# Decoder block on 8 cores: the squared-ReLU MLP in two passes of 1024 tokens, its weights cast from float32 as they are loaded, and attention moved to other stages

**Trace summary.** The page is one execution under the profiler, slowest core; times in us unless marked ns, Lnnn a source line. Parts: engine busy times, 40 slices in busy tenths (PEclk is TensorE's granted clock), DMA queues, the critical chain, the costliest instruction groups (busy, mean ns, idle before and its releaser), DMA issues.

```text
span 3398.7 us, 47085 instructions; the slowest of 8 cores (3366.3 to 3398.7 us)
## 1 busy us (share of the span) xinstructions
PE 3115.4 (92%) x14957; PEld 1463.0 (43%) x14957; DVE 1443.6 (42%) x2743; ACT 873.4 (26%) x1387; POOL 1049.7 (31%) x1021
## 2 busy tenths in 40 slices
PE   3779999799887888899999999999999999999997
PEld 2434545344333333344444444444444444444443
DVE  2223223466788433333335555323666643312212
ACT  2121220231111412132123444212454531200101
POOL 2142330350001423232224666231777742200002
PEclk8889999899999989899999999999999999999998
DMA  7579986566449799897366553437555443534442
GB/s 168 124 125 158 184 165 123 120 140 106 109 116 231 162 184 191 188 174 236 149 211 199 171 171 141 176 149 234 192 152 162 153 174 149 198 149 154 159 158 100
DMA packets 91598, 552.62 MB, mean 163 GB/s; under 512 B 9568, under 2 KB 32224, under 8 KB 60896
## 3 DMA queue, kind: packets, MB, share of 16 engines
q1 hardware_dynamic: 66528, 432.14, 39.6%
q0 software_dynamic: 5760, 96.51, 19.2%
q10 hardware_dynamic: 19072, 20.97, 1.9%
HBM read 605.13 MB, written 116.46 MB: 212 GB/s over the span
## 4 chain that ended last, share of the span: by engine, by line
PE 72%; DMA 13%; DVE 7%; issue 3%; POOL 3%; ACT 1%; SPq 1%; DVEq 0%; POOLq 0%; ACTq 0%
PE ps L930 24%; PE ps L941 24%; PE ps L699 8%; DMA wring<-wb_ff 6%; DMA xq<-x_own 4%; PE ps L756 3%; PE ps L745 3%; PE ps L841 3%; PE ps L844 3%; PE ps L671 2%; POOL sxacc L1553 1%; POOL sxacc L1555 1%; DMA xq<-x_ext 1%; PE ps L686 1%; DMA Vs<-vst 1%
## 5 line engine op out<-in xcount | busy, mean ns | idle before, releaser
L941 PE MATMUL ps<-aT,wring 128*128 128x512 bf16 x4096 | 946.8, 381 | 3.8 <-DVE X L1427 3.8
L930 PE MATMUL ps<-h2T,wring 128*128 128x512 bf16 x4096 | 932.3, 381 | 0.0
L1588 POOL TENSOR_TENSOR acc<-acc,Pb 128x512 f32<-128x512 f32 (+3 forms) x576 | 573.8, 996 | 459.5 <-ACT Pb L1054 430.7
L941 PEld LDWEIGHTS ps<-aT,wring 128*128 128x128 bf16 x4096 | 401.4, 98 | 479.6 <-issue 17.3
L930 PEld LDWEIGHTS ps<-h2T,wring 128*128 128x128 bf16 x4096 | 401.4, 98 | 476.9 <-issue 12.0
L1054 ACT ACTIVATE Pb<-Tx,NEGF 128x512 bf16<-128x512 f32 (+3 forms) x576 | 384.4, 668 | 639.7 <-DVE Tx L1263 328.9
L1263 DVE SCALAR_TENSOR_TENSOR Tx<-ps,Fq 128x512 f32<-128x512 f32 (+3 forms) x576 | 358.1, 622 | 400.4 <-PE ps L745 356.6
L699 PE MATMUL ps<-hT,W 128*128 128x512 bf16 x2048 | 471.2, 387 | 1.0 <-ACT vst L992 1.0
L1500 DVE SCALAR_TENSOR_TENSOR ps<-ps,R 128x512 f32<-128x512 f32 x256 | 178.8, 698 | 415.0 <-PE ps L930 411.4
L1504 DVE TENSOR_TENSOR X<-X,ps 128x512 f32<-128x512 f32 x256 | 175.6, 686 | 399.7 <-PE ps L941 398.9
L1161 ACT ACTIVATE aT<-ps 128x512 bf16<-128x512 f32 x256 | 152.4, 595 | 654.3 <-DVE ps L1500 654.1
(11 more groups left out here) (148 smaller groups left out, 1979.8 us busy)
## 6 DMA issues: line engine op xcount, KB each, us to landing
wring<-wb_ff SPq DMA_DIRECT2D x128, 2048.0 KB, 9.0
wb_ff<-w_ff POOLq DMA_DIRECT2D x32, 2048.0 KB, 23.2
wring<-wb_out SPq DMA_DIRECT2D x16, 2048.0 KB, 8.4
KV<-KTs SPq DMA_DIRECT2D x80, 256.0 KB, 5.7
KV<-Vs SPq DMA_DIRECT2D x80, 256.0 KB, 7.6
xq<-x_ext SPq DMA_DIRECT2D x16, 1024.0 KB, 12.7
W<-w_in POOLq DMA_DIRECT2D x8, 2048.0 KB, 16.7
xq<-x_own SPq DMA_DIRECT2D x16, 1024.0 KB, 23.0
```

Source lines behind the costliest of these rows:

```text
L930: ins = e.matmul(ps[PS_FF[m % 3]][:], lhsT=slot[:, c, j * 128:(j + 1) * 128], rhs=h2T[:, c, :], start=(c == 0), stop=(c == 15))
L941: ins = e.matmul(ps[PS_FF[m % 3]][:], lhsT=slot[:, c, j * 128:(j + 1) * 128], rhs=aT[:, c, :], start=(c == 0), stop=(c == 15))
L1588: e.tensor_tensor(out=a[:, c0:512], in0=a[:, c0:512], in1=Pb[i % 4][:, 0:N], op=ALU.add).then_inc(s_acc, 1)
```

**Old kernel.**

| | before |
|---|---|
| runs | 3407.19 us median of 3 (3393.55, 3407.19, 3549.32) |
| profiled execution | span 3398.7 us on its slowest core (cores 3366.3 to 3398.7 us) |
| TensorE matmul busy | 3115.4 us, 92% |
| VectorE, ScalarE, GpSimd busy | 1443.6 us (42%), 873.4 us (26%), 1049.7 us (31%) |
| mean granted TensorE clock, that core | 0.963 |
| chain that ended last | PE 72%, DMA 13%, DVE 7%, issue 3%, POOL 3% |
| HBM read, written | 605.13 MB, 116.46 MB |

**Computes.**

```python
D_MODEL, BATCH, SEQ, D_FF, N_ATTN_HEADS, HEAD_DIM = 2048, 4, 4096, 8192, 8, 128
h = rmsnorm(x, norm_mix_g)
z = h @ w_in                                   # q, k, v, forget gates, zu, zv
attn = forgetting_attention(q, k, v, log_f)    # causal, 8 heads of 128
gm = chunked_spatial_gating(zu, zv, ...)       # gMLP, chunks of 128 tokens
merged = concat([rmsnorm(attn), rmsnorm(gm)])
x = x + merged @ w_out                         # 2048 x 2048
a = relu(rmsnorm(x, norm_ffn_g) @ w_ff1)       # 2048 x 8192
x = x + (a * a) @ w_ff2                        # 8192 x 2048
return rmsnorm(x, norm_final_g)
```

**Modification.** The MLP runs in two passes of two tiles (1024 tokens). It walks the hidden features in 8 blocks of 1024; each loaded weight block serves both tiles. The bfloat16 copies of w_ff1 and w_ff2 are gone: GpSimd starts DMAs that cast float32 weights straight into the ring (three buffers of 1 MB in bfloat16, 64 pieces a pass). Only w_out is still cast to DRAM, in 8 pieces. Attention of tiles 0 and 1 (192 items) stands beside the query projection, from its group 9 on (before: 64 items from group 5 on), that of tiles 2 and 3 (448 items) beside the first pass; the second pass has none. K and V have 3 buffers instead of 6 there. A second-layer group is 8 matmuls instead of 16, so that there are twice as many additions to X. The output projections of tiles 0 and 1 precede pass 0, those of tiles 2 and 3 precede pass 1. Normalised attention tiles 0 to 2 go through DRAM.

```diff
-NFG = DFF // 2048
+NFG = DFF // 1024
+NP = NCH // 2
-    w_ff1_d = din("w_ff1", [4 * NFG, 128, KC, 512])
-    w_ff2_d = din("w_ff2", [4 * NFG, 128, KC, 512])
+    w_ff1_d = din("w_ff1", [4 * NFG, 128, KC, 256])
+    w_ff2_d = din("w_ff2", [NDG * NFG, 128, 8, 512])
...
-    wring = [at(oH[i], "wring%d" % i, [128, 16, 512], BF16) for i in range(3)]
+    wring = [at(oH[0] + i * 8 * KB, "wring%d" % i, [128, 16, 256], BF16) for i in range(3)]
+    wring2 = [at(oH[0] + i * 8 * KB, "wringb%d" % i, [128, 8, 512], BF16) for i in range(3)]
...
-    for pi in range(NPG):
-        for t in range(NCH):
-            for j in range(4):
-                then_use("q", t, pi, j, (2, 3, 4))
+    q_order = [(pi, t, j) for pi, t in ((0, 0), (1, 0), (0, 1), (1, 1), (0, 2), (0, 3), (1, 2), (1, 3)) for j in range(4)]
+    for pi, t, j in q_order:
+        then_use("q", t, pi, j, (2, 3, 4))
...
-    FILL = 8
-    q_steps = [[] for _ in range(5)] + spread(30, 12) + [[]] + spread(34, 12) + [[], []]
+    Q_LEAD = 9
+    q_steps = [[] for _ in range(Q_LEAD)] + spread(64, 7) + spread(128, 15) + [[]]
+    M_LEAD, M_TAIL = 4, 216
+    m_steps = [[] for _ in range(M_LEAD)] + spread(first[4] - first[2], M_TAIL - 1 - M_LEAD) + [[] for _ in range(32 * NFG - M_TAIL + 1)]
...
         @block.tensor
+                for fg in range(NFG):
+                    for n in range(16):
+                        pc, hf, j = n // 4, n // 2 % 2, n % 2
+                        piece = p_f1(p, fg, pc)
+                        un = 32 * fg + n
+                        if n % 4 == 0:
+                            e.wait_ge(s_wf[piece % 3], 16 * loads_through(piece))
+                        bank_emptied(m_f1(p, fg, n) - 3)
...
+                            ins = e.matmul(ps[PS_FF[m_f1(p, fg, n) % 3]][:], lhsT=wring[piece % 3][:, c, j * 128:(j + 1) * 128],
+                                           rhs=h2T[hf][:, c, :], start=(c == 0), stop=(c == 15))
...
+                        for c in range(8):
...
+                            ins = e.matmul(ps[PS_FF[m % 3]][:], lhsT=wring2[piece % 3][:, c, j * 128:(j + 1) * 128],
+                                           rhs=aT[:, hf, c, :], start=(c == 0), stop=(c == 7))
...
         @block.gpsimd
-            def cast_next():
-                name = cast_order[n_cast[0]]
-                n_cast[0] += 1
-                e.dma_start(out=pieces[name][0][:], in_=pieces[name][1]).then_inc(s_cast[name], 16)
+            def cast_next():
+                i = n_cast[0]
+                n_cast[0] += 1
+                if i < 8:
+                    e.dma_start(out=w_out_b[i], in_=w_out_d[i]).then_inc(s_cast[i], 16)
+
+            def load_ff(piece):
+                e.wait_ge(s_g, groups_through(piece - 3))
...
+                if r < 4:
+                    e.dma_start(out=wring[piece % 3][:], in_=w_ff1_d[4 * fg + r]).then_inc(s_wf[piece % 3], 16)
                 else:
+                    e.dma_start(out=wring2[piece % 3][:], in_=w_ff2_d[NDG * fg + r % 4]).then_inc(s_wf[piece % 3], 16)
...
+                        if n % 4 == 0 or last and n >= 16 and n % 2 == 0:
+                            piece = PIECES * p + 16 + 8 * fg + (n // 4 if n < 16 or not last else 4 + (n - 16) // 2)
+                            if piece + 2 < (PIECES * (p + 1) if p == 0 else N_PIECES):
+                                load_ff(piece + 2)
```

More of the change, by code:

```diff
@@ L121, in build @@
         proj_src[name] = w_in_d[i]
[L124 to L141, removed]
@@ L144, in build @@
[L144 to L163, removed]
+    PIECES = 16 + 8 * NFG
+    N_PIECES = NP * PIECES + 4
@@ new lines, in build, with is_out, loads_through, halves_in_turn @@
+    GROUPS = 32 + 48 * NFG
+    def is_out(piece):
+        return piece < NP * PIECES and piece % PIECES < 16
+    def loads_through(piece):
+        return sum(k % 3 == piece % 3 and is_out(k) == is_out(piece) for k in range(piece + 1))
+    def halves_in_turn(p, fg):
+        return p == NP - 1 and fg == NFG - 1
+    def p_out(t, k):
+        return PIECES * (t // 2) + 8 * (t % 2) + k // 2
+    def p_f1(p, fg, pc):
+        return PIECES * p + 16 + 8 * fg + pc
+    def p_f2(p, fg, k, hf):
+        return PIECES * p + 16 + 8 * fg + 4 + k // 4 + (4 * hf if halves_in_turn(p, fg) else 0)
@@ new lines, in build @@
+    Qm = [A.alloc("Qm%d" % i, [128, 512], BF16) for i in range(2)]
+    Pm = [A.alloc("Pm%d" % i, [128, 512], BF16) for i in range(4)]
+    Fm = [A.alloc("Fm%d" % i, [128, 512], F32) for i in range(2)]
+    accm = [A.alloc("accm%d" % i, [128, 512], F32) for i in range(2)]
+    hlm = A.alloc("hlm", [128, 2, 512], BF16)
+    Lm = A.alloc("Lm", [128, 512], F32)
+    anm_6 = A.alloc("anm6", [128, 512], F32)
+    anm_7 = A.alloc("anm7", [128, 512], F32)
+    assert A.off == oM[2]
+    mTs = at(oM[2], "mTs", [128, NH, 512], BF16)
@@ L413, in build @@
         s_wv = [[sem("w_v%d_%d" % (i, k)) for k in range(4)] for i in range(3)]
-        s_ring = [sem("ring%d" % i) for i in range(3)]
+        s_wo = [sem("ring_out%d" % i) for i in range(3)]
+        s_wf = [sem("ring_ff%d" % i) for i in range(3)]
         s_x = [sem("x_quarter%d" % i) for i in range(4)]
@@ L491, in load_F @@
             def load_F(q, h):
-                e.dma_start(out=Fq[h % 2][:], in_=Fs[h:h + 1, q * 512:(q + 1) * 512].partition_broadcast(128)).then_inc(s_Fq[h % 2], 16)
+                e.dma_start(out=Fr[q // 2][h % 2][:], in_=Fs[h:h + 1, q * 512:(q + 1) * 512].partition_broadcast(128)).then_inc(s_Fq[h % 2], 16)
             def load_q(q, h):
[L495 to L513, removed]
-                    yield
[L515 to L532, removed]
@@ new lines, in load_q, with attention_steps @@
+                e.dma_start(out=(Q1 if q == 1 else Qm)[h % 2][:], in_=QTs[h, :, q * 512:(q + 1) * 512]).then_inc(s_Qx[h % 2], 16)
+            def attention_steps(st):
+                chunks = [(q, h, j) for q in (2 * st, 2 * st + 1) for h in range(NH) for j in range(q + 1)]
+                c = 0
+                for i in range(first[2 * st], first[2 * st + 2]):
+                    q, h, n = items[i][0], items[i][1], items[i][2]
+                    u = unit_of(i)
+                    if n == n_of[q] - 1 or items[i + 1][4] != items[i][4]:
+                        if c + 3 < len(chunks):
+                            e.wait_ge(s_PV, i + 1)
+                            load_kv(*chunks[c + 3])
+                        c += 1
+                    if n == n_of[q] - 1 and u + 2 < 16 * (st + 1):
+                        q2, h2 = (u + 2) // NH, (u + 2) % NH
+                        e.wait_ge(s_PV, i + 1)
+                        load_F(q2, h2)
+                        if q2 == 1 and h2 in (0, 4):
+                            e.wait_ge(s_kst[h2 // 4], 16 * (NT + 1))
+                        if q2 >= 1:
+                            load_q(q2, h2)
+                    if q % 2 == 1 and h == 1 and n == 1:
+                        store_mTa(q - 1)
+                    yield
@@ L644, in _ @@
-            for i in range(4):
-                store_out(NCH - 1, i)
-            e.wait_ge(s_out, 16 * 4 * NCH)
+            mixed_stored(e, NCH - 1)
+            load_kv(2, 0, 0)
+            load_F(2, 0)
+            load_q(2, 0)
+            load_kv(2, 0, 1)
+            load_kv(2, 0, 2)
+            load_F(2, 1)
+            load_q(2, 1)
+            att = attention_steps(1)
+            for un in range(32 * NFG):
+                for _ in m_steps[un]:
+                    next(att)
+                if un == M_TAIL + 6:
+                    e.wait_ge(s_mta, 4 * NH)
+                    load_mTg(3)
+                if 32 * NFG - 28 <= un < 32 * NFG - 24:
+                    load_x(2, un - 32 * NFG + 28)
@@ new lines, in _ @@
+            e.wait_ge(s_g, g_f1(0, NFG - 1, 15) + 1)
+            load_mTa(2)
+            load_mTg(2)
+            o2, o3 = p_out(2, 0), p_out(3, 0)
+            for piece in range(o2, o2 + 4):
+                load_out(piece)
+            store_out(0, 0)
+            load_out(o2 + 4)
+            store_out(0, 1)
+            load_out(o2 + 5)
+            store_out(0, 2)
+            store_out(0, 3)
+            for i in range(2):
+                e.wait_ge(s_out[0][i], 16)
+                load_x(3, i)
@@ new lines, in _ @@
+            load_out(o2 + 6)
+            store_out(1, 0)
+            for i in range(2, 4):
+                e.wait_ge(s_out[0][i], 16)
+                load_x(3, i)
+            store_out(1, 1)
+            load_out(o2 + 7)
+            store_out(1, 2)
+            store_out(1, 3)
+            for piece in range(o3, o3 + 8):
+                load_out(piece)
+            for t in (2, 3):
+                for i in range(4):
+                    store_out(t, i)
+            for t in range(2):
+                for i in range(4):
+                    e.wait_ge(s_out[t][i], 32)
@@ new lines, in _, with bank_emptied @@
+            e.wait_ge(s_mT[1], 32)
+            for k in range(16):
+                if k == 0:
+                    e.wait_ge(s_opa, 16)
```

(167 more changed lines are left out.)

787 lines of the change are left out of this document (392 added, 395 removed).

**Outcome.** Change in run time: +0.46%.

The changed kernel took 3414.36 us (median of 8 runs) against 3405.53 us before (8 runs); the ratio is 1.0046, interval 1.0032 to 1.0060: a change far below 2%, and to the slower side.

A forecast was written before the change was run, and what follows sets the result against it. TensorE's matmuls stay the same, so only its idle time and clock can change. The terms -94 - 15 - 14 + 70 + 20 = -33 us on a median of 3407 gave 3374 us, range 3305 to 3440.

The forecast's parts named there:

- Casts and idle time, -94 us in the MLP and -15 us ahead of the query stage: Without casts, TensorE's idle time and slower clock from about 1100 to 1600 us nearly vanish; values and keys gain 15 us.
- Ring loads issued by GpSimd: Ring loads GpSimd issues between its additions cost, together with the longer joints ahead of both passes, 20 us more.
- the strongest way to a slower kernel: Ring loads wait behind GpSimd's additions, landing 1 us late for each of 128 pieces: about 3500 us; slower overall had 0.07.
- some 70 us of new idle time: Query stage: 192 items need 220 us of VectorE with gaps, about 210 of GpSimd, against 152 us of TensorE work.
- Longer mask operations: Query stage, diagonal items: a mask operation of 0.53 us behind the 0.48 us one, within VectorE's 1.0 us an item.
- TensorE's own time there: Query stage, 192 items beside 23 groups: TensorE has only 79 + 73 = 152 us of work.
- The joints, 20 us: Longer joints ahead of the two passes, together with ring loads issued by GpSimd, cost 20 us more, an estimate.

**Why the prediction was wrong.**

**The outcome and its main cause.** The kernel was forecast at 3374 us, 33 us below before, and took 3414: inside the range of 3305 to 3440, but slower instead of faster. Doing away with the casts of the MLP weights pays nearly what was forecast, and the query stage takes it back: 161.6 us before, 309.5 us after. These 148 us are for 128 more attention items, of which TensorE's own time is about 60 us; the 192 items of the stage took 264.5 us though VectorE had only 207 us of work beside them and GpSimd 213. With the masks left out and GpSimd's additions cut to 8 columns for the items of this stage, the stage took 260.8 us and the kernel 3367 us.

**Casts and idle time, -94 us in the MLP and -15 us ahead of the query stage: nearly right in sum.** With the casts of w_ff1 and w_ff2 taken out of the kernel before and its ring loads kept, it took 3305 us, ratio 0.9702 (0.9669 to 0.9736): 74 us less from the first to the last MLP matmul, 17 us less ahead of the query stage, and 94 to 101 us in all where the forecast had 109. The changed kernel's slowest core reaches the query stage 35 us earlier. That is a gain of the slowest core: on two other cores it was 4 and 6 us. The changed kernel's cores reach it at 551 to 557 us, those of before at 556 to 588 us. Most of what is gained there is a wait of TensorE for the sums of squares that the normalisation needs, which GpSimd adds up once the tokens are loaded. On the slowest cores the loads of the core's own tokens landed in 23.0 us in the median before, and TensorE waited 41.0 us in six waits; without the casts it was 8.5 us and 28.6 us in three waits, in the changed kernel 8.4 us and 17.0 us in one.

**Ring loads issued by GpSimd: no cost.** TensorE waited 6.8 us for them in 132 pieces; the strongest way to a slower kernel, 1 us for each piece, did not come.

**The query stage, "some 70 us of new idle time": this is the step that failed.** The forecast added up the durations of VectorE (205 us), allowed 15 us for gaps, and took the 220 us for the length of the 192 items, with GpSimd's 210 us beside them. The loads were right in sum: VectorE was busy for 206.6 us (187 for the items instead of 170, 20 for evictions and normalising instead of 35) and GpSimd for 213.0 us. The gaps were not: the items took 264.5 us, 58 us more than VectorE's load instead of 15. Against an own time of TensorE of some 170 us, estimated below, that is 95 us of loss instead of 70. TensorE's recorded waits are 81 us of it; the other 14, by estimate, go with a slower clock, for which the forecast had no term (granted clock 0.91 beside these items, 0.97 beside those of before).

Neither load alone explains the stage. Without masks it took 293.0 us, GpSimd busy for 22 us in 25; with small additions 284.9 us; without both 260.8 us. Each engine takes its steps in program order, and an item is handed on from TensorE to VectorE, to ScalarE, and from there to TensorE and GpSimd. VectorE was busy for 78% of the stretch and GpSimd for 81%: one engine's durations added up give a bound that the stage did not reach. That the waits of these engines for each other make the gaps agrees with the three runs; they do not show which hand-over costs how much.

**Longer mask operations are a small part of the miss.** VectorE's mask operation has a median of 734 ns beside full additions (291 ns at its shortest) and 293 ns when the additions are cut to 8 columns. The Trainium skill says why, in "SBUF — State Buffer", section "Who interferes with whom": VectorE and GpSimd share one pair of ports; a VectorE instruction with two inputs in SBUF contends there with a GpSimd instruction that reads SBUF, and so does one in a 2-port mode, where the one that issued first keeps the pair for its whole length and the other is blocked. By that rule, the trace agrees: both mask forms shorten when the additions do. The additions themselves took 1160 ns with masks and 1156 without, so here it was VectorE that paid. But it paid before the change too: the mean of the two forms was 582 ns then and 641 ns after, which is 8 us over 128 operations. The forecast took 0.53 us for each, the median of one form, and so was 14 us short here.

**TensorE's own time there was set too low as well.** The forecast gave it 152 us. In the kernel before, 24 groups and 64 items took 110 us with TensorE full; less 83 us for the groups that is 0.42 us an item of mean width 320, and by width 0.5 for those of tile 1 (416), so about 90 us for all 192 and 170 us with the 23 groups; this last is an estimate. With both cuts the items took 217.2 us, of which TensorE waited 47.5, and that leaves 170 as well. The higher price makes the matmuls moved out of the MLP worth about 60 us, not 49, which went from one stage to the other and changed nothing in the sum.

**The joints, 20 us: too small.** From the end of the gMLP branch to the last MLP matmul the changed kernel is 105 us faster. About 60 of that are items moved away and 74 the casts, so some 29 us were given back. The waits ahead of the output projections are 44 us against 10 before: 20 us for their weights, while stores of X, loads of the next X and these weights filled the DMA engines (share 1.00), 19 us for additions to X. The tail is 6 us longer.

**The sum in hindsight:** -35 (start) +148 (query stage) -105 (MLP and joints) +6 (tail) = +14 us between the two profiled executions, where the forecast had -15, +105, -123 and 0. The start gave 20 us more than forecast and the MLP 18 less, which cancelled by luck; the 43 us of the query stage and the 6 of the tail remained.

**What stays open.** With both cuts the 192 items still took 217 us, against the 170 for TensorE. In that run TensorE waited 31.5 us for exps and 15 us for VectorE, a load of Q and GpSimd together; which of these could be taken away was not tried. A third score bank, taken from the query projection, with scores one item further ahead, gave 3 to 10 us there, and nothing in the changed kernel (313.7 against 309.5 us). More buffers for P (ScalarE waited 13.6 us for GpSimd there in the changed kernel) and a slower pace of items per group were not tried. Why the start came 18 us earlier than in the kernel before without casts (553.4 against 570.9 us) was not tried either; the changed kernel casts w_out in pieces of half the size, and the loads of the other core's tokens landed in 8.5 us instead of 15.9.

**What to carry to other kernels.**

Work that runs free in a stage where TensorE has time to spare for others is not free in a shorter stage: before attention is moved beside fewer matmuls, divide each engine's load by the new length, and do not count on more than what was reached here, 78% to 81%, where several engines pass an item on in program order. Take the durations of small VectorE operations on SBUF tiles from rows in which GpSimd adds beside them, and by their mean: here 0.59 to 0.70 us instead of 0.29, and a median misleads: with the small additions one form had a median of 293 ns and a mean of 418. And a change that removes DMA traffic should be priced by an execution without that traffic, as it showed that 3% was there to be had, before a second change is tied to it.

**What the runs showed of the hardware.**

- A 128 x 128 float32 operation of VectorE took 291 ns at its shortest and up to 1400 ns beside GpSimd additions of 1160 ns; with additions of 8 columns (200 ns) its median was 293 ns. By the means it was 697 ns in the one case and 418 ns in the other.
- GpSimd's 128 x 512 additions took 1160 ns while VectorE's masks ran and 1156 ns without them.
- DMAs that cast float32 into a 1 MB ring buffer landed in 9.5 to 9.8 us (median) and held TensorE up for 6.8 us in 132 pieces. Before, the casts of the same weights to DRAM, in pieces of 2 MB, cost the kernel 3%.
- A matmul of 512 columns is shown with 379 ns, but 928 of them fit into 200 us, 215.5 ns each. "TensorE: Matmul & The Clock Gate" of the Trainium skill, section "Single matmul latency", gives (398 + N) / 2.4 ns for one alone, by estimate 379 ns at 512 columns and 219 ns at 128; the trace agrees, with 379 ns and 219 ns. Busy time of scattered matmuls therefore overstates TensorE's load: beside the 192 items it was shown as busy for 189 of 264.5 us, with an own time of about 170 us by the estimate above.
